# A mixture-of-experts decoder layer: the sample tokens as 64 rows, weight transfers of 1 MB, and stores by half chunks

## The edit

There are four parts. (1) The third chunk is used as 64 rows: its normalised tokens stand twice, columns 512 to 1023 also in partitions 64 to 127, so that the gather multiplies two column blocks with 64 rows each; its two output halves go to the two partition halves of one PSUM bank, and both halves of an item pair's output rows now keep one order, so that one transposed selection (`selT`) serves instead of two. A pair has 5 additions where it had 6. (2) The gather for a pass beyond the last is left out. (3) Rows 512 to 1023 of gate/up and down's weights come in four transfers of 1 MB each, with a release after each block of 128 rows (gate/up) or 256 rows (down). (4) Each half chunk of `X` is stored when its addition is done, six stores in all.

```diff
@@ weights, SyncE
-                at = parts[3 if g == 0 and e[1] else g] + 4096 * u
-                dst = sb[:, at:at + 4096]
+                size = 2048 if g else 4096
+                at = parts[3 if g == 0 and e[1] else g] + size * u
+                dst = sb[:, at:at + size]
                 if g < 2:
-                    rows = 512 * g + 256 * u
-                    src = w_gate_up[0, bass.ds(e[0], 1), rows:rows + 256]
+                    n = 128 if g else 256
+                    rows = 512 * g + n * u
+                    src = w_gate_up[0, bass.ds(e[0], 1), rows:rows + n]
...
-                    src = w_down[0, bass.ds(e[0], 1), 512 * u:512 * u + 512]
+                    src = w_down[0, bass.ds(e[0], 1), 256 * u:256 * u + 256]
...
-                for g in (1, 2):
-                    for u in range(2):
-                        sp.wait_ge(S(used[2 * g + u]), begin)
-                        weights(e, g, u)
+                for u in range(4):
+                    gu_free(begin, 4 + u)
+                    weights(e, 1, u)
+                for u in range(4):
+                    dn_free(begin, u)
+                    weights(e, 2, u)
...
-            sp.wait_ge(S("y_done"), 1)
-            sp.dma_start(y_p[0].rearrange("(c p) d -> p c d", p=128), X[:, 0:2, :]).then_inc(S("y_out"), 16)
-            sp.dma_start(y_s.rearrange("b t d -> (b t) d"), X[0:NS, 2, :]).then_inc(S("y_out"), 16)
-            sp.wait_ge(S("y_out"), 32)
+            for q in range(4):
+                c, cols = q // 2, slice(512 * (q % 2), 512 * (q % 2) + 512)
+                sp.wait_ge(S("y_done"), q + 1)
+                sp.dma_start(y_p[0, 128 * c:128 * c + 128, cols], X[:, c, cols]).then_inc(S("y_out"), 16)
+            sp.wait_ge(S("y_done"), 5)
+            for hf in range(2):
+                sp.dma_start(y_s.rearrange("b t d -> (b t) d")[:, 512 * hf:512 * hf + 512],
+                             X[NS * hf:NS * hf + NS, 2, 0:512]).then_inc(S("y_out"), 16)
+            sp.wait_ge(S("y_out"), 96)
@@ gather, TensorE
-                for k in range(KD):
-                    for c in range(NC):
-                        last = mm(PS[5 + k // 4][:, 128 * (k % 4):128 * (k % 4) + 128],
-                                  xn2[:, c, 128 * k:128 * k + 128], sel[:, c, :], c == 0, c == NC - 1)
+                for j in range(4):
+                    for k in (j, j + 4):
+                        for c in range(2):
+                            mm(PS[5 + k // 4][:, 128 * j:128 * j + 128],
+                               xn2[:, c, 128 * k:128 * k + 128], sel[:, c, :], c == 0, False)
+                    for k in (j, j + 4):
+                        p = NS * (k // 4)
+                        last = mm(PS[5 + k // 4][:, 128 * j:128 * j + 128],
+                                  xn2[p:p + NS, 2, 128 * k:128 * k + 128], sel[p:p + NS, 2, :], False, True)
@@ gate_up, TensorE
-                        elif k % 2 == 0:
-                            pe.wait_ge(S(f"gu_in{k // 2}"), 16 * e + 16)
+                        elif part == 1:
+                            pe.wait_ge(S(f"gu_in{k - 2}"), 16 * e + 16)
...
-                        if k == KD - 1:
-                            last.then_inc(S("gu_done"), 1)
-                        elif k % 2 == 1:
-                            last.then_inc(S(f"gu_used{k // 2}"), 1)
+                        last.then_inc(S("gu_used"), 1)
@@ combine, TensorE
-                for c in range(NC):
-                    for hf in range(2):
-                        q = 2 * c + hf
-                        if q == 3 and not last_pair:
-                            pe.wait_ge(S("gu_ev"), 2 * v + 2)
-                        if q == 5:
-                            pe.wait_ge(S("y_add"), 6 * v + 1)
-                        mm(PS[(5, 6, 7, 1, 0, 5)[q]][:, :], selT[:, hf, 128 * c:128 * c + 128], ysb[:, hf, :], True, True)\
-                            .then_inc(S("combined"), 1)
+                for q in range(4):
+                    c, hf = q // 2, q % 2
+                    if q == 3 and not last_pair:
+                        pe.wait_ge(S("gu_ev"), 2 * v + 2)
+                    mm(PS[(5, 6, 7, 1)[q]][:, :], selT[:, 128 * c:128 * c + 128], ysb[:, hf, :], True, True)\
+                        .then_inc(S("combined"), 1)
+                for hf in range(2):
+                    last = mm(PS[0][NS * hf:NS * hf + NS, :], selT[:, 256:256 + NS], ysb[:, hf, :], True, True)
+                last.then_inc(S("combined"), 1)
@@ down, TensorE
-                        if k % 4 == 0:
-                            pe.wait_ge(S(f"dn_in{k // 4}"), 16 * e + 16)
+                        if k % 2 == 0:
+                            pe.wait_ge(S(f"dn_in{k // 2}"), 16 * e + 16)
...
-                        if k == 3:
-                            last.then_inc(S("dn_used0"), 1)
-                    last.then_inc(S("dn_done"), 1)
+                        if k % 2 == 1:
+                            last.then_inc(S("dn_used"), 1)
@@ the loop, TensorE
-                pe.wait_ge(S("y_add"), 6 * i + 6)
                 for c in range(NC):
-                    tr(PS[4][:, 128 * c:128 * c + 128], selg[:, c, 0:128])
-                    last = tr(PS[7][:, 128 * c:128 * c + 128], selg[:, c, 64:192])
+                    last = tr(PS[4][:, 128 * c:128 * c + 128], selg[:, c, :])
                 last.then_inc(S("sel_T"), 1)
-                gather(i + 2)
+                with pe.If(i < n_iter - 1):
+                    gather(i + 2)
...
-            pe.wait_ge(S("xg"), n_iter + 1)
             combine(n_iter, True)
@@ y_rows, ScalarE
-                copy(ysb[u:u + 64, 1, :], PS[3][u:u + 64, :]).then_inc(S("y_ev"), 1)
+                copy(ysb[64 * t:64 * t + 64, 1, :], PS[3][u:u + 64, :]).then_inc(S("y_ev"), 1)
@@ select_gates, VectorE
-                    for k in range(3):
+                    for k in range(2):
@@ VectorE, before the loop
+                if c == 2:
+                    ts(xn2[NS:128, 2, 512:D], X[0:NS, 2, 512:D], rs[0:NS, 11:12])
...
-            def add_rows(v):
-                for q in range(6):
-                    dve.wait_ge(S("combined"), 6 * v + q + 1)
+            def add_rows(v, last_pair=False):
+                for q in range(5):
+                    dve.wait_ge(S("combined"), 5 * v + q + 1)
...
+                    if last_pair:
+                        dve.drain()
+                        dve.engine_nop().then_inc(S("y_done"), 1)
...
-                take_tokens(i + 2)
-            add_rows(n_iter)
-            dve.drain()
-            dve.engine_nop().then_inc(S("y_done"), 1)
+                with dve.If(i < n_iter - 1):
+                    take_tokens(i + 2)
+            add_rows(n_iter, True)
```

More of the change, by code:

```diff
@@ L172, in decoder_layer @@
         sel = view(take(NC * 128), NC, 128)
-        selg = view(take(NC * 192), NC, 192)
-        selT = view(take(2 * NC * 128), 2, NC * 128)
+        selg = view(take(NC * 128), NC, 128)
+        selT = view(take(NC * 128), NC * 128)
         posI = view(take(NC * ITEMS), NC, ITEMS)
@@ L322, in weights @@
             def weights(e, g, u):
-                at = parts[3 if g == 0 and e[1] else g] + 4096 * u
-                dst = sb[:, at:at + 4096]
+                size = 2048 if g else 4096
+                at = parts[3 if g == 0 and e[1] else g] + size * u
+                dst = sb[:, at:at + size]
                 if g < 2:
-                    rows = 512 * g + 256 * u
-                    src = w_gate_up[0, bass.ds(e[0], 1), rows:rows + 256]
+                    n = 128 if g else 256
+                    rows = 512 * g + n * u
+                    src = w_gate_up[0, bass.ds(e[0], 1), rows:rows + n]
                     arrived = f"gu_odd{u}" if g == 0 and e[1] else f"gu_in{2 * g + u}"
                 else:
-                    src = w_down[0, bass.ds(e[0], 1), 512 * u:512 * u + 512]
+                    src = w_down[0, bass.ds(e[0], 1), 256 * u:256 * u + 256]
                     arrived = f"dn_in{u}"
-                k = 2 if g < 2 else 4
+                k = (2, 1, 2)[g]
                 sp.dma_start(dst.rearrange("p (k n) -> p k n", k=k), src.rearrange("a (k p) n -> p k (a n)", p=128)).then_inc(S(arrived), 16)
@@ L347, in _, with gu_free, dn_free, first_item @@
             for g in range(3):
-                for u in range(2):
[L349 to L358, removed]
-                for u in range(2):
-                    sp.wait_ge(S(used[u]), begin)
+                for u in range(4 if g else 2):
+                    weights((0, 0), g, u)
+            def gu_free(begin, k):
+                sp.wait_ge(S("gu_used"), begin * KD + (k + 1))
+            def dn_free(begin, u):
+                sp.wait_ge(S("dn_used"), begin * 4 + (u + 1))
+            def first_item(e, least=0):
+                return sp.value_load(tab[0:1, bass.ds(e + TAB_ST, 1)], min_val=least, max_val=ITEMS - 1)
+            def part0(e):
+                begin = first_item(e[0] - 1, 1)
+                for u in range(2):
```

(48 more changed lines are left out.)

## The program it belongs to

```python
def _moe(xt, w_router, b_router, w_gate_up, b_gate_up, w_down, b_down):
    logits = (xt @ w_router) + b_router
    top_logit, top_expert = lax.top_k(logits, TOP_K)              # 4 of 32
    gates = jax.nn.softmax(top_logit, axis=-1)
    ...
    def expert_block(args):
        xb, e = args
        gu = xb @ w_gate_up[e] + b_gate_up[e]                     # 1024 x 2048
        gate = jnp.minimum(gu[:, :D_EXPERT], SWIGLU_LIMIT)
        up = jnp.clip(gu[:, D_EXPERT:], -SWIGLU_LIMIT, SWIGLU_LIMIT)
        h = (up + 1.0) * gate * jax.nn.sigmoid(SWIGLU_ALPHA * gate)
        return h @ w_down[e] + b_down[e]                          # 1024 x 1024
    ...
    return jnp.einsum('tkd,tk->td', y_assign, gates)

# in reference():
xt = concatenate([xn_p, xn_s])        # 320 rows: 256 of the prompt, 64 samples
h_p = h_p + yt[:n_p]; h_s = h_s + yt[n_p:]
```

## Baseline

| | before |
|---|---|
| median of 3 runs | 1482.1 us (1481.89 to 1482.47) |
| profiled execution, its own time | 1481.95 us |
| span of the profile | 1480.1 us |
| mean granted TensorE clock | 0.961 |
| TensorE busy | 1294.2 us (87%) |
| VectorE / ScalarE busy | 526.1 us (36%) / 240.9 us (16%) |
| moved by DMA | 431.79 MB, mean 292 GB/s over the span |
| gate/up weights | 128 transfers of 2048 KB, median 24.0 us from issue to landing |
| down weights | 64 transfers of 2048 KB, median 22.0 us |
| chain that ended last | PE 48%, DMA 40%, DVE 4% |

### Profiler output for the unedited kernel

How to read it: one execution, slowest core, us unless ns; L and a number is a source line. 1 busy time by engine, 2 the same in 40 slices (tenths; PEclk the granted TensorE clock), 3 DMA queues, 4 the chain that set the end, 5 groups by cost and what they waited for, 6 DMA issues and landing times.

```text
span 1480.1 us, 20749 instructions
## 1 busy us (share of the span) xinstructions
PE 1294.2 (87%) x7013; PEld 609.9 (41%) x7014; DVE 526.1 (36%) x1157; ACT 240.9 (16%) x545; POOL 41.6 (3%) x70
## 2 busy tenths in 40 slices
PE   4997999997897898768998997768989999999997
PEld 2664666664545243123343343123333344343343
DVE  2245877875325232122232132122222313112333
ACT  1122333332410011001011011001011011000111
POOL 2002000001200000000000000000000000000000
PEclk9999999998998998889999999899999999999999
DMA  9105111110340799999999999999999999999945
GB/s 294 40 19 174 33 33 44 52 33 15 151 194 8 270 415 422 421 417 419 419 379 422 416 419 420 420 420 416 421 421 387 404 417 422 420 419 418 380 176 199
DMA packets 98171, 431.79 MB, mean 292 GB/s; under 512 B 19066, under 2 KB 27573, under 8 KB 65364
## 3 DMA queue, kind: packets, MB, share of 16 engines
q1 hardware_dynamic: 96734, 429.35, 72.1%
q0 software_dynamic: 784, 1.46, 0.4%
q10 hardware_dynamic: 622, 0.59, 0.1%
HBM read 429.51 MB, written 2.23 MB: 292 GB/s over the span
## 4 chain that ended last, share of the span: by engine, by line
PE 48%; DMA 40%; DVE 4%; SPq 2%; DVEq 2%; issue 2%; ACT 2%; ACTq 1%
PE bank L497 44%; DMA arena<-in_w_gate_up_dram 38%; PE bank L500 3%; SPq L334 2%; DVE arena L1295 1%; DMA arena<-in_w_in_dram 1%; DVEq L1575 1%; ACT arena L1057 1%; DMA arena<-in_conv_w_dram 1%; DVE arena L1298 0%; DVE m L1503 0%; DVE s L1545 0%; DVE arena L1538 0%; DVEq L1502 0%; SPq L354 0%
## 5 line engine op out<-in xcount | busy, mean ns | idle before, releaser
L497 PE MATMUL bank<-arena 128*64 128x512 f32 (+12 forms) x6056 | 1180.2, 535 | 129.3 <-DMA arena<-in_w_gate_up_dram 83.3
L497 PEld LDWEIGHTS bank<-arena 128*64 128x64 f32 (+5 forms) x6056 | 504.6, 149 | 765.9 <-issue 553.0
L1298 DVE TENSOR_SCALAR arena<-bank 128x512 f32<-128x512 f32 (+2 forms) x92 | 62.7, 682 | 683.1 <-PE bank L497 673.8
L1057 ACT ACTIVATE arena<-bank 128x256 f32<-128x256 f32 (+3 forms) x264 | 121.5, 486 | 411.9 <-PE bank L500 209.7
L500 PE MATMUL bank<-cst,arena 128*128 128x128 f32 (+4 forms) x647 | 100.9, 288 | 35.8 <-DMA arena<-in_conv_w_dram 13.1
L1263 ACT ACTIVATE arena<-arena 128x512 f32<-128x512 f32 x36 | 22.7, 630 | 552.9 <-DVE arena L1298 552.9
L500 PEld LDWEIGHTS bank<-cst,arena 128*128 128x128 f32 (+4 forms) x647 | 77.5, 147 | 75.5 <-issue 49.8
L1295 DVE TENSOR_TENSOR arena<-arena,bank 128x512 f32<-128x512 f32 (+1 forms) x135 | 83.8, 678 | 18.9 <-PE bank L497 18.4
L1545 DVE TENSOR_REDUCE s<-arena 128x8 f32<-128x512 f32 x64 | 43.9, 686 | 44.6 <-ACT arena L1188 40.5
L1538 DVE SCALAR_TENSOR_TENSOR arena<-arena,cw 128x256 f32<-128x256 f32 x128 | 58.4, 496 | 1.8 <-issue 1.4
L1188 ACT ACTIVATE arena<-bank 128x512 f32<-128x512 f32 x64 | 38.2, 597 | 90.3 <-PE bank L497 89.1
(11 more groups left out here) (179 smaller groups left out, 293.7 us busy)
## 6 DMA issues: line engine op xcount, KB each, us to landing
arena<-in_w_gate_up_dram SPq DMA_DIRECT2D x128, 2048.0 KB, 24.0
arena<-in_w_down_dram SPq DMA_DIRECT2D x64, 2048.0 KB, 22.0
arena<-in_cache_kv_latent_dram SPq DMA_DIRECT2D x64, 128.0 KB, 2.0
arena<-in_w_in_dram SPq DMA_DIRECT2D x2, 2048.0 KB, 16.3
arena<-in_w_out_dram SPq DMA_DIRECT2D x1, 4096.0 KB, 13.2
arena<-in_w_in_dram SPq DMA_DIRECT2D x2, 1344.0 KB, 9.6
arena<-in_w_uq_dram SPq DMA_DIRECT2D x1, 1152.0 KB, 7.7
arena<-in_x_prompt_dram SPq DMA_DIRECT2D x1, 1024.0 KB, 7.3
```

What stands on the lines that cost most here:

```text
L497: return pe.matmul(out, lhsT, rhs, start=a, stop=b)
L1057: return act.activation(out, in_, ACT.Copy)
L1298: return dve.tensor_scalar(out, a, s1, s2, op0, op1) if s2 is not None else dve.tensor_scalar(out, a, s1, None, op0)
```

## Expected

Weight traffic sets the pace while experts stream, TensorE and its feeders the tail. From 1482.1 us, minus 13.2 in the tail, minus 6 of transfer idle, plus 0.7 for copies and branches: about 1463.6 us, range 1456 to 1472.

## Timing with the edit

New time over old: 0.9921, so faster.

The changed kernel takes 1469.89 us (median of 4 runs, 1468.94 to 1470.64), against 1482.28 us for the kernel before in 4 runs (1481.89 to 1483.37). The ratio is 0.9921, with a 95% interval of 0.9909 to 0.9932: 0.8% faster, 12.4 us. The forecast was 18.5 us less.

The account below looks back on a forecast made before the run.

Parts of the forecast that it names:

- The streaming stage: Expert weight streaming: earlier release and the shorter pair recover perhaps half of 11.7 us of idle transfer engines, 6 us.
- The rival: Saturated weight queue: 128 more transfers each leave a 0.2 us gap, 26 us against 19 saved, near 1489; slower 0.04.
- The cost ahead of the loop: Extra copies and branches of the changed kernel were put at perhaps 0.7 us of added time.
- The tail: From 1363.8 us, the last awaited weight arrival, to the end, TensorE and its feeders set the time: minus 13.2 us.
- one row block less after the last arrival: After the last transfer lands, 3.65 us of matmuls remain; with transfers of one row block half does, minus 1.7 us.
- no combine matmul that waits for an addition, two pairs: In the tail, the combine matmul waiting for an addition (0.70 and 1.13 us) goes, before two transposes: minus 3.5 us.
- gather in row halves and fewer transposes, two times: The 5.36 us gather pairs its third chunk's matmuls, minus 0.9, and loses three transposes, minus 0.4: 2.6 us over two.
- no last gather: Near the end the last gather goes; SwiGLU ends only at 1460.3, so 2.0 us of 1457.0 to 1462.4 come back.
- one step less in the last combine: Of the last twelve matmul instructions, 5.42 us, a sixth goes: minus 0.9 us.
- stores sent earlier: After the last addition the stores take 5.7 us; with four of six sent earlier 3.2, minus 2.5 us.

## Afterwards

### Why the prediction was right, and where it was not

The kernel became 12.4 us faster, 0.8%, where 18.5 were forecast. The direction and the range held, and the sum was too large by 6 us: 6.9 too much in the tail (from the last awaited arrival of weights to the end) and 0.7 too little cost ahead of the expert loop, against 1.3 that the streaming stage gained beyond the forecast. So part of the closeness is luck: errors of both signs met in the sum.

The main cause of the gain is that two thirds of the weights come in transfers of 1 MB, each with its own release and its own wait, in place of 2 MB. With this alone the kernel takes 1474.57 us, 6.6 less than the 1481.16 of the kernel before beside it (ratio 0.9955, interval 0.9939 to 0.9972); with everything else alone it takes 1479.51, 0.14% less. The two do not add up to the whole (8 of 12 us). In the profile of everything else alone the loop began 2.2 us later than in the changed kernel and the last down product took 1.2 us longer; whether that is the missing part is not shown.

**The streaming stage: right.** The forecast found 11.7 us in which the transfer engines stood idle, where an expert has two items, and expected half of it back, 6 us, by earlier release and a shorter pair (less work of TensorE for two items). By the same count of the transfer rate 5.6 us of idle are left. The stretch from the loop's first matmul to the last awaited arrival fell from 879.1 to 871.8 us, 7.3 less, and with the transfers alone by 6.6. The half was a guess, so that its size came close is luck; the mechanism is shown. By the runs it is the transfers and hardly the shorter pair: with the pair shorter and the transfers of 2 MB the stretch is 877.9 us. It is not the size by itself either: with 1 MB transfers released in pairs, as late as 2 MB, the stretch is 876.6 us, and with TensorE starting only on pairs of them it is 874.8. The whole gain needs both an early release and an early start. The rival, a gap of an assumed 0.2 us for each of 128 more transfers, did not appear: the rate between the holes is 406 to 431 GB/s before and 408 to 429 after. The Trainium skill, DMA: Bandwidth & Descriptors, section Bandwidth, has a 1 MB transfer at 341 GB/s and one of 16 MB at 425, measured for transfers issued from GpSimd; by that, halving would cost. Here, on SyncE's queue with several transfers under way (20 to 23 us from issue to landing in the median), the rate did not fall.

**The cost ahead of the loop: missed.** The forecast allowed 0.7 us for extra copies and branches. The loop began 1.35 us later in the profile, because the first gather with the bias matmuls took 12.77 us for 10.65. With the gather of 128 rows put back it took 10.67. Most of this is the clock: after the gather began, the granted clock stayed at 0.50 until past 475 us in the changed kernel and until 473 before.

**The tail: the step that failed.** From the last awaited arrival to the end the forecast took 13.2 us off; 116.3 became 109.9, 6.3 less (rounded from 6.34). Term by term, from the chains of the two kernels (the work that ended last, followed back from the end):

| term | forecast us | measured us |
|---|---|---|
| one row block less after the last arrival | 1.7 | 1.7 |
| no combine matmul that waits for an addition, two pairs | 3.5 | 2.1 |
| gather in row halves and fewer transposes, two times | 2.6 | -0.6 |
| no last gather | 2.0 | 0.3 |
| one step less in the last combine | 0.9 | 0.7 |
| stores sent earlier | 2.5 | 2.1 |
| sum | 13.2 | 6.3 |

- *The gather.* The forecast took the third chunk's sixteen matmul instructions at half their cost, as pairs in two row halves. Their weight loads do overlap, but the array changes shape between 128 and 64 rows eight times in one gather, and each change leaves the weight loads idle, about 0.11 us in the loop and 0.22 us at the lower clock. The gather rose from 5.36 to 5.85 us; with 128 rows again, 64 of them zeros, it was 5.36, and that kernel took 1467.50 us. Of the transposes, the three that went gave 0.33 us, but the four behind the gather took 0.60 for 0.45. The Trainium skill, TensorEngine Tiling (Array Packing), section Key Properties, says that a change of the tiling mode drains TensorE; the trace agrees in that the loads stand idle at each change. That the pairing saves 0.9 us was read from a count of instructions. The trace of before already had a sign of the cost: where loads of 32 rows follow loads of 128, the load queue stands idle for 0.84 us, against 0.29 between loads of one shape.

```profile
1399.29 0.14 PEld L497 LDWEIGHTS bank<-arena 128*32 128x32 f32 x4 [0.29 <-issue]
1400.27 0.21 PEld L497 LDWEIGHTS bank<-arena 32*64 32x64 f32 x8 [0.84 <-issue]
```

- *The last gather.* It filled the time in which TensorE waits for SwiGLU (the activation between gate/up and down). The wait went as forecast: from the last gate/up matmul to the transposes that follow it is 4.25 us, where it was 6.17. But TensorE is idle for 3.8 us of it, the granted clock falls from 1.00 to 0.51, about the level of 1.2 GHz, the transposes take 0.95 us for 0.45, and the last down product takes 4.70 us for 3.68. With the useless gather put back, the stretch up to the last combine is only 0.7 us longer and down takes 3.68 us. The forecast saw the wait behind the gather, but held the speed of what follows as given. Even the 0.3 us is a mild case: in the profiles of four other kernels without this gather the stretch took 12.6 to 13.1 us, against 11.7 in the changed kernel and 12.1 before.
- *The waiting combine matmul.* It went, but 1.05 us came back per pair, not 1.8: the other combine matmuls take 4.7 us, longer than the 4.1 us of SwiGLU (1382.4 to 1386.5 us), so TensorE is now its own limit there.
- *Stores and last combine* were right in mechanism and 0.2 to 0.4 us too large. Every kernel that stores at the end has 6.3 us from the last addition's start to the end of the span, every kernel that stores by halves 4.2.

### What to carry to other kernels

Where a stream of weights stalls because single buffers come free late, halve the transfer together with its release and its wait: here 4.8 of 6.1 us were lost with a late release and 3.0 with a late start, and the rate held. Count a matmul in row halves as cheaper only with the changes of shape around it, and order the work so that there are few. Before you take useless work off a waiting TensorE, look at what it runs next and at which clock.

### What was not expected of the hardware

- Weight loads of 64 rows in alternating halves came every 0.13 us against 0.22 for 128 rows (both at a granted clock of 0.50), and a change between the two shapes cost 0.22 us of idle loads.
- TensorE idle for 3.8 us was followed by a granted clock of 0.65 and 0.51 over the next 4 us, and the last down product took 4.70 us for 3.68. After the same idle it took 5.91 us with transfers of 2 MB, 5.66 with two 1 MB blocks released at a time, 5.46 with the gather of 128 rows and 5.28 with TensorE starting only when two such blocks had landed, so that the same idle costs between 1.0 and 2.2 us of this product in different executions.
- In the first gather the clock was still 0.61 from 473 to 476 us in the changed kernel, where it was 0.99 before; this is most of the 2.1 us that the stretch grew. It goes with the form of the gather: in all five kernels with the gather of 64 rows the stretch took 12.8 to 13.0 us and the clock rose some 3 us later, counted from the gather's start, than in the three with 128 rows, where it took 10.65 to 10.70. What in the gather of 64 rows keeps the clock down is not shown.
